# Gates of four tokens placed behind each late block of an expert table

### What is the reference?

```python
def peer_ffn(h, w_q, sub_keys, u, v):               # 128 x 128 = 16384 experts, 8 heads, 16 each
    ...
        s = jnp.einsum('nhpd,hpkd->nhpk', q, sub_keys).astype(jnp.float32)
        top_s, top_i = lax.top_k(s, PEER_TOPK)
        cand = top_s[:, :, 0, :, None] + top_s[:, :, 1, None, :]
        best_s, best_p = lax.top_k(cand.reshape(...), PEER_TOPK)
        i1 = ...; i2 = ...                          # the two halves of each chosen expert's number
        expert = (i1 * N_KEYS + i2).reshape(TOKEN_BLOCK, PEER_HEADS * PEER_TOPK)
        gate = jax.nn.softmax(best_s, axis=-1).reshape(...)
        act = jax.nn.gelu(jnp.einsum('nd,ned->ne', hx, u[expert]), approximate=False)
        return jnp.einsum('ne,ned->nd', gate * act, v[expert])
```

### Which lines change?

The gates are made in groups of four tokens between the u blocks 64 to 127, one group behind each block. The lists are turned after 64 blocks in place of 80, and stay in PSUM. The one-hot rows are made by VectorE in fp32r, four tokens in one operation, with the lists read from PSUM. The gate is split into a high part (VectorE) and a rest (ScalarE), so each token takes two fp32r matmuls. For blocks whose Gelu is done, `weigh` multiplies as before; for later ones it copies the gates to `region`, and `weigh_late` multiplies Gelu (written back to PSUM) with them in place. `onehot` has a buffer of its own, and `X` is no longer saved and loaded again. The group loops are unrolled.

```diff
-        slotT = sb("slotT", [P, 3, S])
+        onehot = sb("onehot", [P, 3, 2, NB], F32R)
+        gate_rest = sb("gate_rest", [P, S])
...
-        U_EARLY = 80
+        U_EARLY = 64
+        GROUPS = S // 4
...
+        second = gate2.rearrange("p (b n) -> p b n", b=2)
+        act_v = region[:, :].rearrange("p (i n) -> p i n", n=S)
...
+        def blocks_done(g):
+
+            return U_EARLY + 2 * (g // 2)
...
-            with pe.Fori(U_EARLY // 8, NK // 8) as r:
-                for k in range(8):
-                    peer_u(k, r)
...
+            def gates(g):
+
+                pe.wait_ge(sem("rows_ready"), g + 1)
+                pe.wait_ge(sem("rest_ready"), g + 1)
+                if g >= 2:
+                    pe.wait_ge(sem("gates_used"), g - 1)
+                rows, high_, rest = (fours(onehot[:, w, g % 2, :]) for w in range(3))
                 for j in range(4):
-                    last = pe.matmul(PS[:, g % 2, j * P:(j + 1) * P], onehot[:, 0, g % 2, j, :],
-                                     onehot[:, 1, g % 2, j, :], start=True, stop=True)
+                    dst = PS[:, 4 + g % 2, j * P:(j + 1) * P]
+                    pe.matmul(dst, rows[:, j, :], high_[:, j, :], start=True, stop=False)
+                    last = pe.matmul(dst, rows[:, j, :], rest[:, j, :], start=False, stop=True)
                 last.then_inc(sem("gates_placed"), 1)
...
+            for g in range(GROUPS):
+                peer_u(U_EARLY + g)
+                gates(g)
+            pe.wait_ge(sem("u_banks_free"), 4 + NK // 2)
...
-            act.dma_start(out.rearrange("(t p) d -> p t d", p=P), X[:, :, :]).then_inc(sem("x_moved"), 16)
...
-            def first_rows(g, r=0):
...
+            def second_rest(g):
+                act.wait_ge(sem("second_ready"), g + 1)
                 for j in range(4):
...
+                    ins = act.activation(fours(onehot[:, 2, g % 2, :])[:, j, :], fours(second[:, g % 2, :])[:, j, :],
+                                         ACT.Copy, scale=gate_rest[:, 4 * g + j:4 * g + j + 1])
+                ins.then_inc(sem("rest_ready"), 1)
+
+            def gelu_late(p):
+                m = U_EARLY + 2 * p
+                b = QUARTERS * AT["u0"] + m + 1
+                act.wait_ge(multiplied[b % RING], nth_split(b))
+                n = 8 * (p + 1)
+                src = PS[:, m % 8 // 2, :].rearrange("p (w s) -> p w s", w=2)
+                if n < S:
+                    act.activation(act_v[:, m:m + 2, n:S], src[:, :, n:S], ACT.Gelu)
+                act.activation(src[:, :, 0:n], src[:, :, 0:n], ACT.Gelu).then_inc(sem("late_gelu"), 1)
+
+            second_rest(0)
+            for g in range(GROUPS):
+                round_quarter(QUARTERS * AT["u0"] + U_EARLY + g + 3)
+                if g + 1 < GROUPS:
+                    second_rest(g + 1)
+                if g % 2:
+                    gelu_late(g // 2)
...
-            dve.sem_inc(sem("gate_banks_free"), 2)
...
+            gate_high = onehot[:, 2, 0, 0:S]
+            link(dve.tensor_copy(gate_high, PS[:, 7, 0:S]))
+            link(dve.tensor_tensor(gate_rest[:, :], PS[:, 7, 0:S], gate_high.bitcast(F32), ALU.subtract))
+            link(dve.tensor_copy(PS[:, 7, S:2 * S], gate_high.bitcast(F32)))
+
+            def rows(g):
+                i1, i2, gate = PS[:, 6, 0:S], PS[:, 6, S:2 * S], PS[:, 7, S:2 * S]
+                tok = slice(4 * g, 4 * g + 4)
+                keys = bc(iota[:, :], 1, 4)
+                if g >= 2:
+                    dve.wait_ge(sem("gates_placed"), g - 1)
+                dve.tensor_tensor(fours(second[:, g % 2, :]), keys, bc(i2[:, tok], 2, P),
+                                  ALU.is_equal).then_inc(sem("second_ready"), 1)
+                dve.tensor_tensor(fours(onehot[:, 0, g % 2, :]), keys, bc(i1[:, tok], 2, P), ALU.is_equal)
+                dve.wait_ge(sem("second_ready"), g + 1)
+                dve.tensor_tensor(fours(onehot[:, 1, g % 2, :]), fours(second[:, g % 2, :]), bc(gate[:, tok], 2, P),
+                                  ALU.mult).then_inc(sem("rows_ready"), 1)
+
+            def weigh(g):
+                dve.wait_ge(sem("gates_placed"), g + 1)
+                n = blocks_done(g)
+                v, placed = act_v[:, :, 4 * g:4 * g + 4], PS[:, 4 + g % 2, :].rearrange("p (n i) -> p i n", n=4)
+                dve.tensor_tensor(v[:, 0:n, :], v[:, 0:n, :], placed[:, 0:n, :], ALU.mult)
+                dve.tensor_copy(v[:, n:NK, :], placed[:, n:NK, :]).then_inc(sem("gates_used"), 1)
+
+            def weigh_late(p):
+                m, n = U_EARLY + 2 * p, 8 * (p + 1)
+                dve.wait_ge(sem("late_gelu"), p + 1)
+                dve.wait_ge(sem("gates_used"), 2 * p + 2)
+                v = act_v[:, m:m + 2, 0:n]
+                dve.tensor_tensor(v, v, PS[:, m % 8 // 2, :].rearrange("p (w s) -> p w s", w=2)[:, :, 0:n],
+                                  ALU.mult).then_inc(sem("u_banks_free"), 1)
+
+            rows(0)
+            rows(1)
+            dve.wait_ge(sem("u_banks_free"), 4 + U_EARLY // 2)
+            for g in range(GROUPS):
+                weigh(g)
+                if g % 2:
+                    weigh_late(g // 2)
+                if g + 2 < GROUPS:
+                    rows(g + 2)
             dve.wait_ge(sem("u_banks_free"), 4 + NK // 2)
```

More of the change, by code:

```diff
@@ L219, in build_program @@
         mtmp = sq1.rearrange("p t n -> p (t n)")[:, 0:2 * NB].rearrange("p (t n) -> p t n", t=2)
-        U_EARLY = 80
-        take = carve(U_EARLY * S)
+        U_EARLY = 64
+        GROUPS = S // 4
+        take = carve(80 * S)
         SX = take(T, 2 * PH, NK)
@@ L235, in build_program, with fours @@
         QTP = M1.rearrange("p t d -> p (t d)").rearrange("p (c s) -> p c s", c=KC)
-        onehot = X[:, :, :].rearrange("p t d -> p (t d)").rearrange("p (w g j k) -> p w g j k", w=2, g=2, j=4)
+        second = gate2.rearrange("p (b n) -> p b n", b=2)
+        act_v = region[:, :].rearrange("p (i n) -> p i n", n=S)
+        def fours(buf):
+            return buf.rearrange("p (j k) -> p j k", j=4)
+        def blocks_done(g):
+            return U_EARLY + 2 * (g // 2)
         take = carve(0)
@@ L412, in _ @@
             sp_.dma_start(out.rearrange("(t p) d -> p t d", p=P), X[:, :, :]).then_inc(sem("x_moved"), 16)
-            sp_.wait_ge(sem("x_moved"), 48)
+            sp_.wait_ge(sem("x_moved"), 16)
         SMALL_ALL, LATER_ALL = 16 * 4, 16 * 5
@@ L971, in _ @@
             ahead("u0", 0, 2)
-            with act.Fori(0, U_EARLY // 8) as r:
+            with act.Fori(0, U_EARLY // 8 - 2) as r:
                 for k in range(0, 8, 2):
                     gelu_u(k, r)
-            act.dma_start(out.rearrange("(t p) d -> p t d", p=P), X[:, :, :]).then_inc(sem("x_moved"), 16)
             act.wait_ge(sem("best_less_max"), 1)
@@ L981, in _ @@
                            ACT.Exp).then_inc(sem("best_exp"), 1)
-            act.wait_ge(sem("slots_saved"), 3)
-            with act.Fori(U_EARLY // 8, NK // 8) as r:
+            with act.Fori(U_EARLY // 8 - 2, U_EARLY // 8) as r:
                 for k in range(0, 8, 2):
                     gelu_u(k, r)
-            def first_rows(g, r=0):
-                if not (isinstance(r, int) and g < 2):
-                    act.wait_ge(sem("gates_placed"), g + 2 * r)
+            def second_rest(g):
+                act.wait_ge(sem("second_ready"), g + 1)
@@ L1011, in round_weights @@
                                ACT.Copy).then_inc(sem("weights_rounded"), 1)
-            act.wait_ge(sem("gate_banks_free"), 2 + S // 4)
+            act.wait_ge(sem("gates_used"), GROUPS)
             for m in range(3):
@@ L1022, in _ @@
             rounding[0] = QUARTERS * AT["v0"] + NK
-            act.dma_start(X[:, :, :], out.rearrange("(t p) d -> p t d", p=P)).then_inc(sem("x_moved"), 16)
             wait_used(act, f"v{U_BLOCKS - 1}")
@@ L1430, in _ @@
             dve.wait_ge(sem("slots_turned"), 1)
[L1431 to L1434, removed]
-            dve.sem_inc(sem("gate_banks_free"), 2)
[L1439 to L1454, removed]
-            dve.wait_ge(sem("u_banks_free"), 4 + NK // 2)
-            dve.wait_ge(sem("x_moved"), 16)
@@ L1483, in _ @@
             wait_used(dve, f"v{U_BLOCKS - 1}")
-            dve.wait_ge(sem("x_moved"), 32)
             dve.wait_ge(sem("gate2_kept"), 2)
```

### What did one profiled run look like?

One profiled execution on the slowest core, in us unless ns is written; L12 is line 12 of the kernel. 1 busy time (PEld: TensorE's weight loads), 2 busy tenths in 40 slices (PEclk: granted clock), 3 DMA queues, 4 the chain that ended last, 5 costly groups with the idle time before them and its releaser, 6 DMA issues.

```text
span 1986.5 us, 28971 instructions
## 1 busy us (share of the span) xinstructions
PE 1684.7 (85%) x10051; PEld 1443.1 (73%) x10051; DVE 1091.3 (55%) x1650; ACT 889.9 (45%) x1456; POOL 1143.9 (58%) x482
## 2 busy tenths in 40 slices
PE   2775786999999996579999997799979888687878
PEld 2553444999999995568888886799859754487867
DVE  6677323599700008878888886735161571345453
ACT  1333202555555559975455543375553350233232
POOL 0658102789986880028888885756943400275676
PEclk9898767999999999999999998898987999788989
DMA  7674213455455550015555554444533203243443
GB/s 260 218 248 165 75 50 117 152 182 179 168 190 174 186 184 27 0 43 190 193 195 194 190 192 153 147 163 138 189 117 119 104 1 116 96 156 119 151 144 131
DMA packets 79490, 288.75 MB, mean 145 GB/s; under 512 B 8769, under 2 KB 9281, under 8 KB 79298
## 3 DMA queue, kind: packets, MB, share of 16 engines
q1 hardware_dynamic: 78160, 283.51, 41.3%
q10 hardware_dynamic: 1266, 4.36, 0.7%
HBM read 285.75 MB, written 2.10 MB: 145 GB/s over the span
## 4 chain that ended last, share of the span: by engine, by line
PE 71%; DVE 9%; ACT 7%; POOL 5%; issue 3%; DMA 3%; ACTq 1%; SPq 0%; DVEq 0%; POOLq 0%
PE PS L323 20%; PE PS L325 19%; PE PS L324 19%; PE PS L321 6%; POOL low L1687 5%; ACT X L991 4%; DMA ring<-in_stream 3%; PE PS L425 1%; ACT high L829 1%; DVE hTl L1172 1%; DVE hTh L1171 1%; PE PS L694 1%; DVE region L1265 1%; ACT region L877 1%; PE PS L523 1%
## 5 line engine op out<-in xcount | busy, mean ns | idle before, releaser
L1687 POOL TENSOR_TENSOR low<-ring,high 128x1024 fp32r<-128x1024 f32 x448 | 1102.0, 2476 | 825.5 <-ACT high L829 824.8
L829 ACT ACTIVATE high<-ring 128x1024 fp32r<-128x1024 f32 x448 | 471.3, 1058 | 504.8 <-PE PS L325 405.6
L323 PE MATMUL PS<-hTh,high 128*128 128x256 f32 (+1 forms) x1728 | 500.1, 289 | 66.1 <-POOL low L1687 36.7
L324 PE MATMUL PS<-hTl,high 128*128 128x256 f32 (+1 forms) x1728 | 497.6, 288 | 0.0
L325 PE MATMUL PS<-hTh,low 128*128 128x256 f32 (+1 forms) x1728 | 496.8, 288 | 0.0
L323 PE MATMUL PS<-high,hTh 128*128 128x512 f32 (+1 forms) x960 | 378.9, 395 | 39.7 <-POOL low L1687 20.1
L323 PEld LDWEIGHTS PS<-hTh,high 128*128 128x128 f32 (+1 forms) x1728 | 331.4, 192 | 69.5 <-DVE hTl L1172 29.0
L324 PE MATMUL PS<-low,hTh 128*128 128x512 f32 (+1 forms) x960 | 374.7, 390 | 0.0
L325 PE MATMUL PS<-high,hTl 128*128 128x512 f32 (+1 forms) x960 | 374.4, 390 | 0.0
L324 PEld LDWEIGHTS PS<-hTl,high 128*128 128x128 f32 (+1 forms) x1728 | 331.5, 192 | 0.1
L325 PEld LDWEIGHTS PS<-hTh,low 128*128 128x128 f32 (+1 forms) x1728 | 331.0, 192 | 0.0
(11 more groups left out here) (256 smaller groups left out, 1443.0 us busy)
## 6 DMA issues: line engine op xcount, KB each, us to landing
ring<-in_stream SPq DMA_DIRECT2D x536, 512.0 KB, 3.2
X<-in_x SPq DMA_DIRECT2D x1, 1024.0 KB, 5.0
region<-in_band ACTq DMA_DIRECT2D x1, 1024.0 KB
result<-X ACTq DMA_DIRECT2D x1, 1024.0 KB, 5.8
X<-result ACTq DMA_DIRECT2D x1, 1024.0 KB, 4.9
result<-X SPq DMA_DIRECT2D x1, 1024.0 KB, 4.0
region<-in_skeys ACTq DMA_DIRECT2D x1, 512.0 KB
region<-in_consts ACTq DMA_DIRECT2D x1, 352.0 KB, 2.8
```

Source lines behind the costliest of these rows:

```text
L323: pe.matmul(out_, sh, mh, start=start, stop=False, **kw)
L324: pe.matmul(out_, sh, ml, start=False, stop=False, **kw)
L829: act.activation(high[:, b % RING, :], ring[:, b % RING, :], ACT.Copy).then_inc(rounded[b % RING], 1)
L1687: pool.tensor_tensor(low[:, b % RING, :], ring[:, b % RING, :], high[:, b % RING, :].bitcast(F32), ALU.subtract).then_inc(left[b % RING], 1)
```

### How fast was the old version?

| | before |
|---|---|
| median of 3 runs | 1992.43 us (1988.84 to 1996.98) |
| profiled execution, time | 1988.24 us |
| profiled execution, span | 1986.5 us |
| TensorE busy | 1684.7 us (85%) |
| VectorE busy | 1091.3 us (55%) |
| ScalarE busy | 889.9 us (45%) |
| GpSimd busy | 1143.9 us (58%) |
| mean granted TensorE clock | 0.931 |

### Faster or slower?

Change in run time: -3.9%.

The changed kernel takes 1917.0 us (median of 3 runs, 1912.12 to 1917.42) against 1992.43 us: the ratio is 0.9612, 95% interval 0.9573 to 0.9652. The span of the profiled execution falls from 1986.5 to 1915.2 us.

A forecast was written before the change was run, and what follows sets the result against it. TensorE was taken to bound the late blocks, 3.8 us each with its group; 60 us added plus 7 us fill and drain, against 131 us of gate loop, saves about 64 us: 1928 us, range 1893 to 1968.

The forecast's parts named there:

- TensorE stays the limit: Late u blocks with a gate group each: TensorE 3.7 us a block, above VectorE 3.1 and ScalarE 3.0 us.
- The period of a late block with its group: u blocks 64 to 127: TensorE 2.87 us plus eight matmuls at about 0.1 us, 3.7 us; with engine waits 3.8 us.
- The work of VectorE: Per late block: three operations at about 687 ns, product and copy 0.8 us, half a late product 0.2 us; 3.1 us.
- that of ScalarE: Per late block: a rounding of 1.06 us, four scaled copies at up to 386 ns, half of two Gelu pieces; 3.0 us.
- The added cost: Groups behind 64 late blocks: 64 x 0.93 = 60 us, plus 7 us fill and drain, replacing 131 us; saves about 64 us.
- The way to a slower kernel: Late blocks: VectorE's new operations wait for GpSimd's subtraction, about 2054 us; slower by over 0.5% had chance 0.07.
- The row that the prediction gave for it: Profile before: operations reading PSUM took 417 ns for 256 elements, while SBUF casts of 128 elements took 2336 ns.
- the price put on it: If VectorE waits for GpSimd: 3.1 + 2.66 = 5.8 us a block, 64 x 2.9 = 186 us and 7 replacing 131.
- moving X out and back is off the path: Saving and reloading X, which the change drops, was claimed to be off the path; no size given.

### Why was the prediction right, and the step it left out?

The main cause: the gates were a stage of their own, 129.6 us in which the tables did not advance, and now they run in the shadow of the matmuls of 64 blocks, where they cost TensorE 0.88 us a group and 63.7 us in all. With the same new groups put behind all blocks the kernel took 2004.5 us on another chip, where the kernel before took 1986.4 us: a group by itself costs 2.39 us there and cost 1.94 us in the old loop. So the overlap is the gain, not the group.

Step by step:

- "TensorE stays the limit" was right. It has no idle time in the late blocks from 650 to 750 us, and with four of the eight gate matmuls left out the period fell from 3.75 to 3.31 us and the kernel to 1885.4 us on the other chip, a ratio of 0.9489 in place of 0.9612.
- The period of a late block with its group was put at 3.8 us, of which 3.7 us was TensorE and the rest waits between engines. It is 3.75 us, with no waits in it: a gate matmul takes 0.110 us (0.44 us for four), a little above the 0.1 us assumed. So a matmul price a little too low and a wait that does not exist made up for each other. The work of VectorE was put at 3.1 us and is 2.75 us (36.6 of every 50 us), that of ScalarE at 3.0 us and is 2.6 us.
- The added cost was put at 60 us and 7 us to fill and drain, against 131 us of gate loop, a gain of 64 us. The traces show 63.7 against 129.6 us, a gain of 65.9 us.
- The step left out: the sum took the late blocks of the kernel before at 2.87 us throughout. They took 7.6 us more, for the most part since ScalarE ran the exponential of the gates behind 80 blocks and TensorE waited 4.0 us for the lists, at 600 to 610 us, with the granted clock at 0.50 behind it. With the exponential ahead of the last 16 of these blocks and ScalarE's wait for the saved lists put off to the gate loop, the kernel before took 6.1 us less. This is the largest term between the forecast of 1928 us and the 1917.0 us measured. The smaller ones nearly cancel: between the traces the groups gave 1.9 us and the v stage 1.6 us more than forecast, and the u stage started 3.9 us later. The traces differ by 71.3 us and the medians by 75.4 us; these last 4 us lie within the spread of the kernel before (1988.84 to 1996.98 us). The profile before showed the wait in plain sight, 69 us of VectorE for ScalarE.
- The way to a slower kernel, VectorE's row operations waiting for GpSimd's subtractions, did not happen: they took 0.68 us each beside them. The reason given, the operand in PSUM, is what the chip shows: with the lists in SBUF two of the three operations took 1.19 and 1.79 us on average and up to 2.91 us, and the kernel 1954.3 us, where the changed kernel would take about 1909 us on that chip by its ratio, an estimate. The row that the prediction gave for it could not show this: those operations of 417 ns ran from 607.8 to 608.9 us in a pause of GpSimd of 8.4 us. So this step was right with evidence that did not carry it, and in that it had luck. The Trainium skill, page "GPSIMD Engine Reference", section "8. Key points", says that GpSimd's SBUF interfaces are shared with VectorE and that VectorE instructions with two SBUF inputs contend for them; the trace agrees, with one such operation at 2.91 us beside a subtraction and at 0.68 us with none. But the price put on it, a whole subtraction more for every group and 5.8 us a block, was too high: with the lists in SBUF the period rose to 4.34 us. Per group the two operations took 1.62 us more and not 2.66 us, as some of them run in the pauses of GpSimd or start ahead of it.
- That moving X out and back is off the path was not tried by itself, but the stages leave no time for it: 65.9 us of the groups, 7.6 us of the late blocks and 1.6 us of the v stage, less the 3.9 us by which the u stage starts later, are 71.2 of the 71.3 us. With the exponential moved ahead in the kernel before, X is still saved, and TensorE had no idle time from 600 to 610 us while it went out.

### What carries over to other kernels?

Work that has a stage of its own on engines that idle elsewhere is worth moving under a stage that another engine bounds, even if it gets dearer there: what counts is what it adds to the bounding engine, here 0.88 us of TensorE for a group that costs VectorE 2.4 us or more. The other engines must still fit into the period: VectorE had 2.75 us of work in 3.75 us, and once its operations waited for GpSimd it was busy 49.4 of 50 us and set a period of 4.34 us. Before such a move, look for what a busy neighbour will share with the moved work; an operand left in PSUM kept VectorE's operations at 0.68 us beside GpSimd's. And look where an engine that works in program order holds a small operation behind many large ones while another waits for it: moving one such operation and one wait gave 6 us here.

### What did the runs show of the hardware that was not expected?

A gate matmul of 128 columns takes 0.110 us in the stream of TensorE (with four of them left out of each group the period fell from 3.75 to 3.31 us), and one of 256 columns in the u blocks 0.1195 us (2.87 us for 24): half the columns save 8%. Each matmul here has a weight load of its own (428 loads to 428 matmuls in 50 us). The Trainium skill, page "TensorE: Matmul & The Clock Gate", section "LDWEIGHTS (loading the stationary operand)", gives a load's time in ns as its columns divided by 1.2, an estimate of 107 ns for 128. The spacing of 0.110 us is close to that, but the records of the loads themselves last 192 ns and overlap one another. That the load is the cause was not tried apart.

The granted clock was 0.50 (the 1.2 GHz level) for 140 us of the gate loop when the new groups ran behind the blocks, with TensorE busy 113.4 us of them, and 0.97 in the old loop with 76.0 of 123 us busy. What tells the two apart stays open. It does not bear on the verdict on those groups, since VectorE had no idle time in these 140 us.
